# Gate and up bias rows of an expert unit: one matmul of 128 stationary columns in place of two of 64

**Profiler page.** One profiled execution on the slowest core, in us unless ns is written; L12 is line 12 of the kernel. 1 busy time (PEld: TensorE's weight loads), 2 busy tenths in 40 slices (PEclk: granted clock), 3 DMA queues, 4 the chain that ended last, 5 costly groups with the idle time before them and its releaser, 6 DMA issues.

```text
span 2544.2 us, 55605 instructions
## 1 busy us (share of the span) xinstructions
PE 2404.4 (95%) x19047; PEld 1353.9 (53%) x19048; DVE 1548.4 (61%) x1848; ACT 1258.3 (49%) x1343; POOL 823.1 (32%) x941
## 2 busy tenths in 40 slices
PE   6999987899999979999999999999999999999998
PEld 2555553677765544555454545454455555555553
DVE  2222237566645675813719173758898778799986
ACT  1111135356642244713618163657787657778762
POOL 1122222410002444522424242434444434433432
PEclk9999989899999979999999999999999999999999
DMA  8000025430013275913919375789999999999986
GB/s 324 30 19 19 9 86 201 122 97 0 0 50 144 91 257 168 357 34 118 338 29 351 103 260 194 267 298 360 361 361 358 357 336 334 322 396 392 393 307 219
DMA packets 179671, 538.10 MB, mean 211 GB/s; under 512 B 20480, under 2 KB 36914, under 8 KB 179566
## 3 DMA queue, kind: packets, MB, share of 16 engines
q1 hardware_dynamic: 150428, 487.60, 50.5%
q0 software_dynamic: 26656, 46.85, 8.4%
q10 hardware_dynamic: 2532, 2.94, 0.3%
HBM read 492.92 MB, written 45.00 MB: 211 GB/s over the span
## 4 chain that ended last, share of the span: by engine, by line
PE 55%; DVE 6%; issue 5%; ACT 2%; DMA 1%; ACTq 1%; POOL 0%; SPq 0%; DVEq 0%; POOLq 0%
PE psum L2125 42%; PE psum L2012 5%; DVE arena L1866 4%; PE psum L2112 2%; PE psum L2117 2%; ACT arena L1671 1%; PE psum L2106 1%; PE psum L2192 1%; PE psum L2193 1%; DMA arena<-in_b_down 1%; PE psum L2033 0%; DMA arena<-expert_inputs,arena 0%; ACT arena L1713 0%; PE psum L2021 0%; DMA expert_lists<-arena 0%
## 5 line engine op out<-in xcount | busy, mean ns | idle before, releaser
L2125 PE MATMUL psum<-arena 128*64 128x512 bf16 x12528 | 1395.9, 381 | 39.7 <-ACT arena L1671 30.2
L2125 PEld LDWEIGHTS psum<-arena 128*64 128x64 bf16 x12528 | 720.7, 111 | 678.2 <-ACT arena L1671 42.9
L1866 DVE TENSOR_TENSOR arena<-arena 128x2048 bf16<-128x2048 f32 x384 | 860.9, 2286 | 147.8 <-ACT arena L1671 147.7
L1671 ACT ACTIVATE arena<-arena 128x2048 bf16<-128x2048 f32 x384 | 725.9, 1908 | 145.4 <-DVE arena L1866 89.0
L1582 POOL DMA_INDIRECT expert_sums<-arena x90 | 202.5, 2250 | 624.3 <-issue 605.8
L565 PE MATMUL psum<-arena 128*128 128x512 f32 (+2 forms) x864 | 300.6, 507 | 1.1 <-ACT arena L421 1.1
L565 PEld LDWEIGHTS psum<-arena 128*128 128x128 f32 x864 | 151.6, 192 | 134.7 <-issue 130.0
L1922 DVE TENSOR_TENSOR arena<-psum,arena 128x512 bf16<-128x512 f32 x87 | 59.8, 687 | 232.7 <-ACT arena L1717 232.7
L1552 POOL DMA_INDIRECT arena<-expert_inputs,arena x88 | 143.5, 1630 | 167.3 <-PE psum L2106 136.9
L1713 ACT ACTIVATE arena<-psum 128x1024 bf16<-128x1024 bf16 x87 | 88.6, 1019 | 144.5 <-issue 144.5
L1717 ACT ACTIVATE arena<-psum 128x512 bf16<-128x512 f32 x87 | 51.2, 589 | 192.7 <-PE psum L2112 192.3
(11 more groups left out here) (296 smaller groups left out, 2106.1 us busy)
## 6 DMA issues: line engine op xcount, KB each, us to landing
arena<-in_w_gu SPq DMA_DIRECT2D x256, 1024.0 KB, 17.4
arena<-in_w_down SPq DMA_DIRECT2D x128, 1024.0 KB, 14.6
arena<-in_w_ada SPq DMA_DIRECT2D x12, 2048.0 KB, 10.0
arena<-in_x_sample SPq DMA_DIRECT2D x16, 512.0 KB, 3.5
arena<-in_w_in SPq DMA_DIRECT2D x3, 2048.0 KB, 20.0
expert_sums<-arena SPq DMA_DIRECT2D x10, 512.0 KB, 6.7
expert_inputs<-arena SPq DMA_DIRECT2D x10, 512.0 KB, 2.9
x_after_mixing<-arena SPq DMA_DIRECT2D x9, 512.0 KB, 2.6
```

Of the source, the lines that this page charges most:

```text
L1671: nc.scalar.activation(high(e, p, c), raw[p][c], ACT.Copy).then_inc(sem(f"hi_made{c}"), 1)
L1866: nc.vector.tensor_tensor(w_lo[p][c], raw[p][c], high(e, p, c), ALU.subtract).then_inc(sem(f"lo_made{c}"), 1)
L2125: last = nc.tensor.matmul(bank(b)[group(g)], part[:, cols], w[:, kk, g * H:(g + 1) * H], start=opens and kk == 0, stop=closes and kk == 1)
```

**Timings so far.**

- median of three runs: 2542.64 us (2541.93 to 2546.54)
- the profiled execution's own time, its span: 2545.9 us, 2544.2 us
- TensorE matmul busy: 2404.4 us (95%), 19,047 instructions
- TensorE weight load busy: 1353.9 us (53%)
- VectorE, ScalarE busy: 1548.4 us (61%), 1258.3 us (49%)
- granted TensorE clock: 0.979 of full speed

**Task.**

```python
xs = tok[src]                                   # rows sorted by expert
gu = lax.ragged_dot(xs, w_gu, group_sizes) + b_gu[e_sorted]
g, u = gu[:, :EXPERT_FF], gu[:, EXPERT_FF:]     # EXPERT_FF = 1024
g = jnp.minimum(g, SWIGLU_LIMIT)
u = jnp.clip(u, -SWIGLU_LIMIT, SWIGLU_LIMIT)
act = (u + 1) * (g * jax.nn.sigmoid(SWIGLU_ALPHA * g))
out = lax.ragged_dot(act, w_down, group_sizes) + b_down[e_sorted]
```

**Modification.** The loop over the two halves of the bank goes. One matmul takes both 64-column blocks of `pickrow` as 128 stationary columns and writes all 128 partitions of the bank; the 512 moving elements are the same.

```diff
                 def bias(b, rows, first):
-                    for g in range(2):
-                        nc.tensor.matmul(bank(b)[group(g)], pickrow[:, (first + g) * UNIT:(first + g + 1) * UNIT], rows, start=True, stop=False)
+                    nc.tensor.matmul(bank(b), pickrow[:, first * UNIT:(first + 2) * UNIT], rows, start=True, stop=False)
```

**Estimate beforehand.** TensorE was taken to bound the stretch. Between 10 us saved at up and 21 us lost at gate, a net loss of 0.03 us a unit, 3 us over 87 units, gave 2545.5 us, range 2534 to 2558 us.

**Effect.** Change in run time: +0.59%.

The changed kernel takes 2560.25 us (median of four runs, 2558.02 to 2561.11) against 2542.74 us, which is the kernel before with a fourth run added: a ratio of 1.0059, with a 95% interval of 1.0047 to 1.0071, that is 12 to 18 us more. Its profiled execution took 2561.11 us with a span of 2559.4 us and a granted TensorE clock of 0.981, so the clock did not fall. TensorE has 174 matmuls fewer (18,873) and is busy 2416.9 us, 12.5 us longer.

The account below looks back on a forecast made before the run.

Parts of the forecast that it names:

- TensorE bounds the stretch, so a slot mostly reaches the end: Units' chain of waits: TensorE time saved or added mostly reaches the end; longest product waits for weight parts sum to 30.2 us.
- One matmul of 128 columns streams as long as a pair of 64, so halving the instructions does not halve the time: Both biases: one 128-column matmul over 512 elements takes about 0.22 us, against 0.216 us for an ordinary product pair.
- At up the passage only moves: Up bias: the 0.12 us passage between 64-column and 128-column work moves from before the bias to behind it, by itself nothing.
- The load can hide behind the long bias matmul: Up bias: if the 0.12 us is merely a weight load, it can hide behind the bias matmul, saving 10 us.
- A small net loss, about 0.03 us a unit, since some of either price will hide: Gate and up together: the saving at up and the cost at gate leave a net loss of 3 us.
- the worst case of gate: Gate bias among 64-column work: one passage in and one out at 0.12 us each, 0.24 x 87 = 21 us lost.
- the case in which loads hide: Gate bias: if the loads of both added passages hide, the change costs nothing there.

**Why the prediction was right in its direction and too small in its size.**

The main cause: laying the gate bias with 128 stationary columns puts one piece of 128-column work among 64-column products. Each passage from one width to the other costs TensorE 0.10 to 0.12 us, and a unit now has four of them rather than two. Per unit that is +0.22 us in the chain of waits (its pieces sum to 17.14 us before and 17.36 us after), times 87 units 19 us. In the two profiled executions 14.1 us of that reached the end of the units; the kernel took 17.5 us more (2542.74 to 2560.25 us, interval 12 to 18 us).

- "TensorE bounds the stretch, so a slot mostly reaches the end": held in the main. With matmuls added to each unit, 78% to 84% of the time that the chain shows for a unit came through (with two pairs of 64-column matmuls added, 29.7 us of 87 x 0.44 = 38 us). Part of the rest went into the wait for weight parts, which fell from 30.2 to 24.3 us in that run's rows. The prediction read the chain over 10 us, where it stays on TensorE. Between 1500 and 2000 us of the trace before, TensorE's products have only 50.2% of the chain; where the expert changes it runs through VectorE and ScalarE, and in those units the waits took added time up.
- "One matmul of 128 columns streams as long as a pair of 64, so halving the instructions does not halve the time": held. Where only same-width work stands ahead of it, behind the transposes, the matmul has 0.22 us of the chain, as a pair has among products.
- "At up the passage only moves": held. With the up bias alone laid by one matmul the kernel took 2544.89 us against 2544.88 us.
- "The load can hide behind the long bias matmul": wrong. Behind the 128-column bias the 64-column products still start late, 10.48 us in place of 10.36 and 5.30 in place of 5.18. The weight loads were not drawn ahead over these passages: the load path stood idle for 0.23 to 0.41 us at each of the four in a unit, against about 0.1 us at most between work of one width.
- "A small net loss, about 0.03 us a unit, since some of either price will hide": this is the step that failed. Nothing hid inside a unit. The prediction had the right price (0.12 us for a passage) and the right count (one in and one out at gate, 21 us), set it as the worst case of gate, and then took a mean with the case in which loads hide. The forecast of 2545.5 us was so 15 us short, and the measured 2560.25 us lies above the range, whose top was 2558 us; the largest chance, 0.45, was on a change within 0.2%, and it was 0.59%. With the gate bias alone laid by one matmul the kernel took 2556.72 us (7 to 16 us more), and its units together grew as under the whole change, from 1541.4 to 1555.3 us (1555.5 us with both).

That the passage and not the matmul has the price is shown by two extra 128-column matmuls a unit: apart among the products they took 2607.26 us and side by side 2593.22 us, with the same instructions, in a PSUM bank of their own; two pairs of 64 columns, at the places of the two apart, cost only 29.7 us over the kernel before where the 128-column ones cost 62.4 us.

The Trainium skill, TensorEngine Tiling (Array Packing), section Key Properties, says that changing the tiling mode, not just the tile, drains TensorE. The traces agree that the change of width costs, 0.10 to 0.12 us each time. Whether this is a drain of the array or a weight load (97 ns for 128 columns) that can't start early was not taken apart by a run and stays open. At these passages the load's record starts only when the matmul's does, and that fits both.

**What to carry to other kernels.**

Count the passages between stationary widths along TensorE's order, before and after a change, and price each from a place in the trace where one already stands; here a matmul of 128 columns cost only its streaming beside other 128-column work, and two passages more among 64-column work. Two matmuls of 64 columns side by side are already as fast as one of 128 (0.216 and 0.22 us), so merging them wins nothing in itself. Where a row shows a price and no row shows it hidden, take the whole price as the likeliest case.

**What the runs showed of the hardware.**

- A pair of 64-column matmuls over 512 elements, with a weight load for each, takes 0.216 us in steady state (5.18 us / 24), and one 128-column matmul 0.22 us.
- A passage between the widths costs 0.10 to 0.12 us in the chain, in both directions, and 0.094 us of kernel time as four a unit measured it (32.7 us / 348), since part of it went into waits.
- The weight load of 128 bfloat16 columns has a median of 97 ns, and in the trace before one of 64 columns for the same bias has 107 ns, the two of a pair overlapping to 0.11 us: a load of half the columns is not the cheaper one. The Trainium skill, TensorE: Matmul & The Clock Gate, section Step-by-step: what each phase is for, says that weight loads are drawn ahead of matmuls in flight, under conditions that it names. The traces agree within one width: before the change the gate pair's load starts at 1581.36 us and its matmul at 1581.57 us. At the passages shown here, the load and the matmul start together.
